# Modulation as multiply-and-sum passes on VectorE, and one slot table ahead of the experts' loop

### What does this kernel compute?

```python
mod_x = jax.nn.silu(c) @ ada_w[l] + ada_b[l]                 # c: 1 x 1024, ada_w: 1024 x 6144
mod_c = (jax.nn.silu(c_ctx) @ ada_w[l] + ada_b[l])[None]     # only its shift and scale for norm 1 are used
sh1, sc1, g1, sh2, sc2, g2 = jnp.split(mod_x, 6, axis=-1)
...
order = jnp.argsort(e_flat)                                  # (token, expert) pairs by expert
dest = pad_start[e_s] + jnp.arange(n_assign, dtype=jnp.int32) - start[e_s]
tok_buf = jnp.full((n_pad,), t, jnp.int32).at[dest].set(t_s)
w_buf = jnp.zeros((n_pad,), jnp.float32).at[dest].set(w_s)
...
xb = h_pad[tok]                                              # one block: 128 rows of one expert
yb = (jax.nn.silu(xb @ w1[e]) * (xb @ w3[e])) @ w2[e]
acc.at[tok].add((yb * wt[:, None].astype(yb.dtype)).astype(acc.dtype))
```

### What does the change do?

Modulation: the weight is stored with the output channel on the partition, 128x1024 a tile. A 128x2048 buffer with both condition vectors, repeated on every partition, is loaded (1 MB) and put through Silu on ScalarE at the head of each of the two layers. VectorE then makes one multiply-and-sum pass of 1024 elements for each tile, and a second one for the eight tiles of a layer that both conditions need (64 passes in all). The tiles have two buffers of their own. The loads of tiles and of ring slots are issued in the order of the plan. Experts: eight ranks per token are kept instead of a table by expert; 32 products of width 200 fill, once and ahead of the loop, the tables of destination, token and weight for up to 100 blocks. In the loop GpSimd copies one column of a table ahead of each gather and scatter, and the comparison, the eight small products and their conversions are gone.

```diff
 # layer's loads, SyncE
-                    for r in range(RING):
...
+                    sp_.dma_start(condb, cond_in).then_inc(s["cond_in"], 16)
...
+                    def load_ada(t):
+                        if t >= 2:
+                            sp_.wait_ge(s["ada_v"], 2 * (t - 1) if t - 2 < ADA_BOTH else ADA_BOTH + t - 1)
+                        sp_.dma_start(adaring[:, t % 2, :],
+                                      ada_in[bass.ds(layer * ADA_LAYER + t, 1)].rearrange("a p n -> p (a n)")
+                                      ).then_inc(ada_ready[t % 2], 16)
+                    for st in PLAN:
+                        if st[0] == "ada":
+                            load_ada(st[1])
+                        elif st[0] == "proj" and SLOT_AT[st] == at_slot:
+                            load_slot(at_slot)
+                            at_slot += 1
 # TensorE, layer
-                    def ada(t):
-                        w = slot(SLOT_AT[("ada", t)])
-                        for k in range(KD):
-                            last = mm(bank[7][:, 2 * t:2 * t + 2], w[:, k * P:(k + 1) * P], cond[:, k, :],
-                                      start=(k == 0), stop=(k == KD - 1))
 # ScalarE, layer, ahead of the plan (norm is its first step)
+                    act.wait_ge(s["cond_in"], 16)
+                    af(condb, condb, ACT.Silu).then_inc(s["cond_a"], 1)
 # VectorE, layer
+                    def ada(t):
+                        if t == 0:
+                            dve.wait_ge(s["cond_a"], 1)
+                        dve.wait_ge(ada_ready[t % 2], 16 * (t // 2 + 1))
+                        w = adaring[:, t % 2, :]
+                        if t < ADA_BOTH:
+                            if t:
+                                dve.wait_ge(s["ada_v"], 2 * t)
+                            v.tensor_tensor_reduce(adajunk, w, condb[:, 1024:2048], 1.0, 0.0, ALU.mult, ALU.add,
+                                                   accum_out=ares[:, 1, t:t + 1]).then_inc(s["ada_v"], 1)
+                            dve.wait_ge(s["ada_v"], 2 * t + 1)
+                        else:
+                            dve.wait_ge(s["ada_v"], ADA_BOTH + t)
+                        v.tensor_tensor_reduce(adajunk, w, condb[:, 0:1024], 1.0, 0.0, ALU.mult, ALU.add,
+                                               accum_out=ares[:, 0, t:t + 1]).then_inc(s["ada_v"], 1)
 # TensorE, experts
-                        last = mm(bank[0][:, 0:2], hot[:, b, c, :], cur[:, b, c, 1:3], start=(c == 0), stop=(c == CH - 1))
-                        info(i, u + 3)
+                def slots(c):
+                    pe.wait_ge(s["slot_v"], 3 * (c + 1))
+                    for k in range(8):
+                        last = mm(bank[0][:, 0:2 * NB], in_slot[:, c % 2, k, :], spread[:, c % 2, k, :, :].rearrange("p a n -> p (a n)"),
+                                  start=(c == 0 and k == 0), stop=(c == CH - 1 and k == 7))
+                for c in range(CH):
+                    slots(c)
+                for o in range(KD):
                     shared_down(o)
 # GpSimd, experts
+                    nc.gpsimd.tensor_copy(toki[:, b:b + 1], column(tok_all, i, u)).then_inc(s["tok_p"], 1)
+                    nc.gpsimd.tensor_copy(sdst[:, u % UN:u % UN + 1], column(dst_all, i, u)).then_inc(s["dst_p"], 1)
 # VectorE, experts: routing
+                for c in range(CH):
+                    one_w = pick[:, (c % 2) * 512:(c % 2) * 512 + 512].rearrange("p (k e) -> p k e", k=8)
+                    R(v.tensor_tensor(one_w, kidx[:, c, :].unsqueeze(1).to_broadcast([P, 8, NE]),
+                                      rc[:, R_RANK:R_RANK + 8].unsqueeze(2).to_broadcast([P, 8, NE]), ALU.is_equal))
+                    R(v.tensor_tensor(one_w, one_w, wts[:, c, :].unsqueeze(1).to_broadcast([P, 8, NE]), ALU.mult))
+                    R(v.tensor_reduce(row_w[:, c, :, 1], one_w, AX, ALU.add), c == CH - 1)
 # VectorE, experts: ahead of the loop
+                def slots(c):
+                    step("slot_v", v.tensor_tensor(in_slot[:, c % 2, :, :], rc[:, R_IOTA:R_IOTA + P].unsqueeze(1).to_broadcast([P, 8, P]),
+                                                   j8[:, c, :].unsqueeze(2).to_broadcast([P, 8, P]), ALU.is_equal))
+                    for half in range(2):
+                        step("near_v", v.tensor_tensor(near, rc[:, R_IOTA:R_IOTA + NB].unsqueeze(1).to_broadcast([P, 4, NB]),
+                                                       b8[:, c, ks].unsqueeze(2).to_broadcast([P, 4, NB]), ALU.is_equal), True)
+                        step("slot_v", v.tensor_tensor(spread[:, c % 2, ks, :, :], near.unsqueeze(2).to_broadcast([P, 4, 2, NB]),
+                                                       row_w[:, c, ks, :].unsqueeze(3).to_broadcast([P, 4, 2, NB]), ALU.mult), True)
 # VectorE, in the loop
-                        hot_of(i, u + 3)
                         gate(i, u)
-                        index(i, u + 3)
```

More of the change, by code:

```diff
@@ L48 @@
 ADA_LAYER = NADA // L
+ADA_BOTH = 8
+ADA_ORDER = list(range(8)) + list(range(16, 32)) + list(range(8, 16)) + list(range(32, 48))
+M_SHIFT1, M_GATE1, M_SHIFT2, M_SCALE1, M_SCALE2, M_GATE2 = 0, 8, 16, 24, 32, 40
 LEVELS = 6
@@ L64, in slots_of @@
     for st in plan:
[L65 to L68, removed]
+        if st[0] == "proj":
             i = st[1]
@@ L161, in count_before, with first_block @@
     return sum(1 for t in range(i) if on_dve(t) == dve)
-def first_block(nc, stream, cols, gates_w, lru_w, mk, bf, xT, sums, CST, cond, mod):
+def first_block(nc, stream, cols, gates_w, lru_w, mk, bf, xT, sums, CST, cond_in, ada_in, mod):
     ctx = ExitStack()
@@ L205, in first_block @@
         sqt = lat[:].rearrange("p k t -> p (k t)")[:, 0:2048].rearrange("p (b j t) -> p b j t", b=2, j=2)
+        condb = part(32, 4)
+        adaring = lat[:].rearrange("p k t -> p (k t)")[:, 0:2 * SLOT].rearrange("p (b n) -> p b n", b=2)
+        adajunk = lat[:].rearrange("p k t -> p (k t)")[:, 2 * SLOT:2 * SLOT + SLOT // 2].bitcast(BF16)
         Sst = part(38, 1).rearrange("p (h t) -> p h t", h=GH)
@@ L254, in first_block @@
         scrS = sb("scrS", [P, 128])
+        ares = sb("ares", [P, 2, ADA_LAYER])
         ident = CST[:, K_ID:K_ID + P]
@@ L268, in first_block @@
         w_ready = [sem(f"w_ready{r}") for r in range(RING)]
-        allsems = list(s.values()) + w_ready
+        ada_ready = [sem(f"ada_ready{r}") for r in range(2)]
+        allsems = list(s.values()) + w_ready + ada_ready
         def proj_emptied(eng, i):
@@ L319, in _, with load_slot @@
                                   lru_w[bass.ds(layer, 1)].rearrange("a p n -> p (a n)")).then_inc(s["small_in"], 16)
-                    for r in range(RING):
[L321 to L329, removed]
+                    sp_.dma_start(condb, cond_in).then_inc(s["cond_in"], 16)
+                    def load_slot(j):
+                        if j >= RING:
+                            sp_.wait_ge(s["slot_used"], j - RING + 1)
+                        sp_.dma_start(ring[:, j % RING, :], stream[bass.ds(layer * NSLOT + j, 1)].rearrange("a p n -> p (a n)")
+                                      ).then_inc(w_ready[j % RING], 16)
+                    def load_ada(t):
[4 more added lines that the diff above has]
+                                      ).then_inc(ada_ready[t % 2], 16)
+                    at_slot = 0
+                    for st in PLAN:
[4 more added lines that the diff above has]
+                            at_slot += 1
+                    for j in range(at_slot, NSLOT):
+                        load_slot(j)
                 @block.tensor
@@ L728, in proj @@
                         elif MQ0 <= i < MKR:
+                            if i == MQ0:
+                                act.wait_ge(s["ada_v"], ADA_LAYER + ADA_BOTH)
                             af(lat[:, i - MQ0, :], b[:], ACT.Copy).then_inc(s["evict_a"], 1)
@@ L762, in u @@
                             act.wait_ge(s["u_mm"], n + 1)
+                            if n == 0:
+                                act.wait_ge(s["ada_v"], ADA_LAYER + ADA_BOTH)
                             if li > 1:
@@ L1010, in x_ @@
                         dve.wait_ge(s["inv_v"], n_of["inv_v"])
-                    def adaout():
-                        dve.wait_ge(s["ada_mm"], ADA_LAYER)
-                        v.tensor_copy(mod[:, bass.ds(layer * ADA_LAYER, ADA_LAYER), :],
-                                      bank[7][:, 0:2 * ADA_LAYER].rearrange("p (t n) -> p t n", n=2)).then_inc(s["ada_v"], 1)
+                    def ada(t):
[13 more added lines that the diff above has]
+                                               accum_out=ares[:, 0, t:t + 1]).then_inc(s["ada_v"], 1)
+                    def adaout():
+                        dve.wait_ge(s["ada_v"], ADA_LAYER + ADA_BOTH)
+                        v.tensor_copy(mod[:, bass.ds(layer * ADA_LAYER, ADA_LAYER), 0:1], ares[:, 0, :].unsqueeze(2)
+                                      ).then_inc(s["ada_out"], 1)
```

(98 more changed lines are left out.)

90 lines of the change are left out of this document (24 added, 66 removed).

### What does the profiler show before the change?

The page is one execution under the profiler, slowest core; times in us unless marked ns, Lnnn a source line. Parts: engine busy times, 40 slices in busy tenths (PEclk is TensorE's granted clock), DMA queues, the critical chain, the costliest instruction groups (busy, mean ns, idle before and its releaser), DMA issues. The chain is left out here.

```text
span 2998.5 us, 31333 instructions
## 1 busy us (share of the span) xinstructions
PE 2822.0 (94%) x10830; PEld 1670.4 (56%) x10830; DVE 976.7 (33%) x2396; ACT 585.9 (20%) x1105; POOL 219.0 (7%) x214
## 2 busy tenths in 40 slices
PE   7999999999799999999879989979999999999978
PEld 5666754458566675445745443544555555555548
DVE  4234311453423431244342255324222222222212
ACT  3101123322210112332221233010111111111110
POOL 0000000210000000021000000000111111111110
PEclk8899999999779999999989988969999999999998
DMA  3231112101223101210131100025888878888845
GB/s 132 91 113 50 36 50 70 57 22 64 87 91 113 50 31 48 77 50 29 56 121 55 57 15 0 32 81 221 299 294 306 294 288 296 294 291 302 303 158 211
DMA packets 82950, 392.18 MB, mean 131 GB/s; under 512 B 18592, under 2 KB 18720, under 8 KB 64800
## 3 DMA queue, kind: packets, MB, share of 16 engines
q1 hardware_dynamic: 62976, 357.18, 33.5%
q0 software_dynamic: 19872, 33.60, 3.4%
HBM read 389.66 MB, written 39.85 MB: 143 GB/s over the span
## 5 line engine op out<-in xcount | busy, mean ns | idle before, releaser
L378 PE MATMUL bank<-hT,ring 128*128 128x512 f32 x1216 | 555.1, 612 | 3.8 <-DMA ring<-in_stream 2.8
L2037 PE MATMUL ps<-expert_weights,xbT 128*128 128x512 f32 x1088 | 478.2, 592 | 1.8 <-ACT xbT L2133 1.8
L378 PEld LDWEIGHTS bank<-hT,ring 128*128 128x128 f32 x1216 | 234.3, 197 | 278.9 <-issue 273.8
L2037 PEld LDWEIGHTS ps<-expert_weights,xbT 128*128 128x128 f32 x1088 | 206.6, 190 | 261.5 <-issue 259.3
L2059 PE MATMUL ps<-expert_weights,gT 128*128 128x512 f32 x544 | 244.9, 593 | 1.2 <-DVE y L2377 0.8
L2193 POOL DMA_INDIRECT xb<-h2rows,toki x70 | 71.3, 1019 | 1131.0 <-DVE toki L2351 682.5
L2059 PEld LDWEIGHTS ps<-expert_weights,gT 128*128 128x128 f32 x544 | 98.0, 190 | 99.2 <-issue 97.6
L2368 DVE COPY sdst<-dsti 128x1 int32<-128x1 int32 x68 | 10.4, 154 | 383.2 <-issue 279.4
L1419 PE MATMUL ps<-hT,ring 128*128 128x512 f32 (+1 forms) x352 | 134.2, 539 | 0.0
L2145 ACT ACTIVATE gT<-ps 128x256 f32<-128x256 f32 x68 | 26.1, 384 | 548.2 <-PE ps L2047 548.2
L422 PEld LDWEIGHTS bank<-cond,ring 128*128 128x128 f32 x768 | 101.8, 209 | 15.5 <-issue 14.4
(11 more groups left out here) (448 smaller groups left out, 3882.2 us busy)
## 6 DMA issues: line engine op xcount, KB each, us to landing
expert_weights<-in_expert_up SPq DMA_DIRECT2D x68, 2048.0 KB, 11.0
ring<-in_stream SPq DMA_DIRECT2D x208, 512.0 KB, 3.5
expert_weights<-in_expert_down SPq DMA_DIRECT2D x68, 1024.0 KB, 6.5
expert_weights<-expert_rows SPq DMA_DIRECT2D x8, 2048.0 KB, 19.6
expert_weights<-in_stream SPq DMA_DIRECT2D x6, 512.0 KB, 6.8
arena<-in_const SPq DMA_DIRECT2D x1, 2432.0 KB, 14.1
xT<-in_x SPq DMA_DIRECT2D x2, 1024.0 KB, 6.3
h2rows<-mixed SPq DMA_DIRECT2D x4, 512.0 KB, 2.6
```

Source lines behind the costliest of these rows:

```text
L378: last = mm(b[:], w[:, k * P:(k + 1) * P], hT[:, k, :], start=(k == 0), stop=(k == KD - 1))
L2037: last = mm(bank[3 + b], xbT[:, b, k, :], wup[:, u % UN, k * 512:(k + 1) * 512], start=(k == 0), stop=(k == KD - 1))
```

### How long did it take before?

| | |
|---|---|
| time, median of 3 | 2997.4 us (2997.31 to 3000.83) |
| profiled execution, its span | 2998.5 us |
| TensorE matmul busy | 2822.0 us, 94% |
| VectorE busy | 976.7 us, 33% |
| ScalarE, GpSimd busy | 585.9 us, 219.0 us |
| 100 to 200 us, TensorE, VectorE busy, DMA share | 97.16 us, 29.52 us, 0.31 |
| 200 to 300 us, the same | 93.77 us, 45.27 us, 0.21 |
| 2100 to 2700 us (experts' loop), TensorE, VectorE busy | 600.00 us, 166.68 us |
| 2100 to 2700 us, granted clock, DMA share, traffic | 1.00, 0.82, 295 GB/s |

### What was expected?

The prediction took TensorE to bound the kernel in both places that change. Its terms were 2997.4 - 163 + 14 (heads) + 24 (waits in layers) + 14 (table), about 2887 us, stated as 2890 with a range of 2868 to 2930.

### Did it help?

Faster: a run takes 3.2% less time than it did.

The kernel takes 2901.06 us, median of 4 runs (2898.15 to 2902.12), against 2997.36 us for the kernel before on the same chip: a ratio of 0.9676, 95% interval 0.9659 to 0.9692. That is about 96 us less.

A forecast was written before the change was run, and what follows sets the result against it.

The forecast's parts named there:

- What leaves TensorE's stream shortens the path, in both parts: Layers and experts' loop: TensorE bounds both, so removed products shorten the path unless a new wait fills the gap; 163 us.
- 163 us would leave the stream: TensorE: modulation products, 98.8 us, plus small products in the experts' loop, about 65 us for 68 blocks.
- the sum (2887 us): Whole kernel: 2997.4 - 163 + 14 + 24 + 14, about 2887 us, stated as 2890.
- 7 us given back at the head of each layer: Layer heads: the norm's root stands behind a 1 MB load, a Silu and a table load; 14 us in all.
- 12 us a layer: Sums of squares and preparation of chunks: TensorE's waits lose the modulation tile and find a pass ahead; 24 us.
- the preparation of chunks: Inside a layer: one of the steps where TensorE waits for VectorE and ScalarE, within the 12 us a layer.
- 64 passes at 1.25 us: VectorE in the layers: 64 passes of 1024 elements, 80 us, most hidden because VectorE is a third busy there.
- the slower side: Whole kernel: passes take twice the estimate, loop becomes DMA-bound, the 163 us are lost; about 3010 us, slower chance 0.04.
- That side's other step: Layers: in the two-buffer order of loads, the multiply-and-sum passes also hold up the projections' weights; no separate size given.
- About 14 us for the table ahead of the loop: Between routing and shared expert's down product: four chunks at about 4.3 us each; about 14 us shows after overlap.
- DMA carries the shorter block: Experts' loop: DMA share rises from 0.82 to about 0.9 as the block shrinks from 12.2 to 11.2 us.

### Why the prediction came out as it did

The forecast was 2890 us (2868 to 2930); the kernel takes 2901 us, 96 us less than before. The main cause: TensorE is full, and about 149 us of small products left the order of its instructions (its stream), 93 in the layers and 56 in the experts' loop, while 52 us came back as waits and new work. Point by point:

- **What leaves TensorE's stream shortens the path, in both parts: right, and it is the main cause.** With the loop's small products put back alone, on constant tiles and with unused results, the loop took 847.7 us, where it took 848.2 before the change and 791.8 after it, although VectorE was still spared its comparisons (91.5 us busy in 600, 166.7 before). With the modulation's small products put back alone the kernel took 2980.92 us, and the trace shows about 93 us that they take in the stream. That VectorE was spared work in the loop gave nothing.
- **163 us would leave the stream: too much, and this is the term that was mis-sized.** The forecast took 98.8 us for the modulation and 65 us for the loop from sums of busy time. The busy time of a group counts its last record to its end, though the next group has started. The group in the loop is busy for 0.95 us, but the next one starts 0.81 us after it. What the stream really gained is 56 us in the loop and 93 us in the layers, 149 in all. The 14 us between these and 163 are the distance of the sum (2887 us) from the result.
- **7 us given back at the head of each layer: right.** The 1 MB load and its Silu stand ahead of the norm's square root in ScalarE's order. TensorE's wait for the norm's rows went from 0.6 to 9.3 us in the first layer and from 0.6 to 7.0 us in the second, and the first projection starts 7.0 and 6.5 us later, counted from the norm's first product (7.24 to 14.24 us, 5.52 to 12.01 us). With the load and the Silu put behind the square root the wait is 0.6 us again and the kernel takes 2883.85 us.
- **12 us a layer, because the steps in which TensorE waits lose the tile that filled them and find a pass ahead of them: right in sum, and right on the sums of squares, but not on the preparation of chunks.** The wait for the sums of squares grew by 9.7 us in the first layer and 9.5 in the second. With passes of 16 columns in place of 1024 it fell by 3.7 us in the first layer; the other 6.0 us come of the tiles that no longer fill TensorE's stream while VectorE works off the decay step. The waits in the preparation of chunks and the inversion did not grow. Instead TensorE waits for the ring of weights, 1.0 us in the first layer and 3.6 in the second, which the forecast had not in its sum. That makes 23.8 us against 24; the close agreement is in part luck.
- **64 passes at 1.25 us: right.** One takes 1.22 us, and 0.08 us to read its sum. The Trainium skill, VectorE: DVE Perf Modes, section The TRN2 errata, gives (N + 151)/0.96 ns for a float32 addition of two tensors. An estimate by it for the pass, which is another operation, is 1.224 us for 1024 elements, and the trace agrees with medians of 1.216 and 1.224 us. The pass at twice the price, on which the slower side rested, did not come. That side's other step, passes that hold up the projections' weights, is there but small: of the 4.6 us of waits for the ring 3.7 went with the passes of 16 columns.
- **About 14 us for the table ahead of the loop: right.** The stretch from the router to the first expert product grew from 66.6 to 81.4 us.
- **DMA carries the shorter block: right.** Its share is 0.86 at 319 GB/s, where about 0.9 was forecast, and TensorE shows no wait for weights in the loop.

Each part by itself, the table took the kernel to 2955.12 us and the modulation to 2939.34 us, against 2997.15 us: 42.0 and 57.8 us, which add up to the whole (96 us) within 4 us.

### What carries over to other kernels?

Price what leaves a full engine by the distance from its group's start to the next group's start, not by the group's busy time: with many short groups the sum of busy time was 6 to 17% too high here. Products with two moving columns cost TensorE nearly as much as products with 128 (0.81 against 0.87 us for eight records), so where TensorE is full and VectorE is not, they are worth moving even though VectorE needs 1.2 us for each eight products of the program. And a new operation put first in an engine's order, with a load to wait for, delays whatever stands behind it: look there for what the path needs before it needs the new result.

### What did the runs show that had not been expected?

- Eight records with two moving columns took 0.81 us of the stream at the granted clock of 1.00, 101 ns each with its 128x128 weight load, and eight with 128 columns 0.87 to 0.91 us (2309.95 to 2310.82 after the change, 2311.73 to 2312.64 before). The width hardly mattered. The Trainium skill, TensorE: Matmul & The Clock Gate, section Back-to-back issue gap, gives about 81 ns for each product in a sustained stream of weight loads and products of 128 columns; these float32 records take 109 to 114 ns at 128 columns, and the trace decides.
- The sums of squares, 32 records with one moving column, run at a granted clock of 0.50 (1.2 GHz) in both kernels, and the projection right behind them starts at it: 9.72 us before the change and 9.35 after, against 7.03 at 1.00. The longer wait ahead of them did not add to this, although the clock had begun to fall in it: from 75 to 86 us after the change TensorE is busy for 0.18 us at a mean granted clock of 0.73, from 74 to 84 us before it for 7.51 us at 0.94. TensorE before and after, from the sums to the end of the projection (stretch; length, busy; granted clock, DMA share, GB/s):

```profile
84.00:92.00 8.00, 7.65 (x36) 0.50 0.00 0
92.00:104.00 12.00, 12.00 (x29) 0.67 0.28 87
```

```profile
86.00:92.50 6.50, 6.50 (x32) 0.50 0.27 83
92.50:102.00 9.50, 9.50 (x20) 0.75 0.31 110
```

- GpSimd copies a column of a table in 0.20 us, but the gather behind it starts 0.85 us after the copy's end (2306.05 to 2306.89 us). In a block of 11.39 us that costs nothing.
